# Three of the weight loads issued as 120 rows and 8 rows in a hybrid decoder layer on eight cores

### What does this kernel compute?

```python
h = rms_norm(x, norm1_g)
proj = jnp.einsum('bsd,de->bse', h, w_in)
...                                   # gated conv, window attention, gated delta rule -> mix
x = x + jnp.einsum('bse,ed->bsd', mix, w_out)
h2 = rms_norm(x, norm2_g)
hid = jnp.square(jax.nn.relu(jnp.einsum('bsd,df->bsf', h2, w_up)))
return x + jnp.einsum('bsf,fd->bsd', hid, w_down)
```

### Which lines change?

The loads that begin with chunks 144, 200 and 256 (each 1 MB, of the MLP) are issued in two parts: rows 120 to 127 first, with a semaphore `eight_rows` of their own, then rows 0 to 119 with the load's usual semaphore. TensorE waits for both before it reads chunk 144, 200 or 256. Ahead of the second and third of these loads the sync queue waits until the 8 rows of the one before have landed. Bytes, slots and order of the loads stay as they are.

```diff
@@ -44,6 +44,7 @@
 FIRST_PAIR, LAST_PAIRS = 12, 6
+BY_FIFTEEN = (144, 200, 256)
@@ -312,6 +313,7 @@
         half_loaded, last_half = sem("half_loaded"), sem("last_half")
+        eight_rows = sem("eight_rows")
@@ -570,6 +572,13 @@
                     source = weights[first * size:(first + n) * size]
+                    if c in BY_FIFTEEN:
+                        to, of = slots(c, n).rearrange("p u j n -> p (u j n)"), source.rearrange("(p x) -> p x", p=P)
+                        if BY_FIFTEEN.index(c) > 0:
+                            sp.wait_ge(eight_rows, 16 * BY_FIFTEEN.index(c))
+                        sp.dma_start(to[P - 8:P], of[P - 8:P]).then_inc(eight_rows, 16)
+                        sp.dma_start(to[0:P - 8], of[0:P - 8]).then_inc(raw_loaded[u % FLYING], 16)
+                        continue
                     sp.dma_start(slots(c, n).rearrange("p u j n -> p (u j n)"), source.rearrange("(p x) -> p x", p=P)).then_inc(
                         raw_loaded[u % FLYING], 16)
@@ -1326,6 +1335,8 @@
             def landed(c):
                 pe.wait_ge(raw_loaded[LOAD_OF[c] % FLYING], raw_value(c))
+                if c in BY_FIFTEEN:
+                    pe.wait_ge(eight_rows, 16 * (BY_FIFTEEN.index(c) + 1))
```

### What did one profiled run look like?

How to read it: one execution, slowest core, us unless ns; L and a number is a source line. 1 busy time by engine, 2 the same in 40 slices (tenths; PEclk the granted TensorE clock), 3 DMA queues, 4 the chain that set the end, 5 groups by cost and what they waited for, 6 DMA issues and landing times.

```text
span 529.2 us, 6135 instructions; the slowest of 8 cores (525.5 to 529.2 us)
## 1 busy us (share of the span) xinstructions
PE 457.2 (86%) x2473; PEld 225.0 (43%) x2473; DVE 154.1 (29%) x321; ACT 126.5 (24%) x222; POOL 27.0 (5%) x41
## 2 busy tenths in 40 slices
PE   8999999999999997999999998666766676567667
PEld 7788946787443233655333332221222122122122
DVE  3887744655468995021110000000000000000000
ACT  5874564461414313231010010000000000000000
POOL 2000000000591000000000000000000000000000
PEclk9999999999999997999999999999999999999999
DMA  8999999999999999999999999999999999999994
GB/s 218 336 335 330 337 341 331 340 344 327 336 341 329 345 341 347 338 329 334 344 340 342 339 340 340 339 334 339 339 346 334 342 339 343 329 331 334 341 322 158
DMA packets 27131, 174.56 MB, mean 330 GB/s; under 512 B 3024, under 2 KB 3296, under 8 KB 7648
## 3 DMA queue, kind: packets, MB, share of 16 engines
q1 hardware_dynamic: 26784, 172.60, 96.9%
q10 hardware_dynamic: 320, 1.58, 0.9%
HBM read 173.90 MB, written 0.27 MB: 329 GB/s over the span
## 4 chain that ended last, share of the span: by engine, by line
DMA 55%; PE 31%; DVE 10%; ACT 1%; SPq 1%; issue 1%; POOL 1%; DVEq 0%; ACTq 0%
DMA landing<-in_weights 32%; DMA late_landing<-in_weights 12%; PE main L1319 8%; DMA work_landing<-in_weights 6%; PE main L1312 6%; DMA hi_landing<-in_weights 6%; PE main L1313 6%; PE main L1314 6%; PE side L1539 2%; DVE elim L1200 2%; DVE elim L1196 2%; DVE y L1238 2%; DVE q_all L1147 1%; DVE v_all L1147 1%; POOL du L656 1%
## 5 line engine op out<-in xcount | busy, mean ns | idle before, releaser
L1319 PE MATMUL side<-landing,h_late 128*64 128x512 f32 x264 | 62.9, 600 | 24.2 <-DMA landing<-in_weights 24.2
L1048 DVE TENSOR_TENSOR mix<-q_sq_all 128x256 f32<-128x256 f32 x16 | 6.8, 426 | 246.4 <-ACT q_sq_all L862 246.4
L1312 PE MATMUL main<-w_hi,h_both 128*128 128x512 f32 (+1 forms) x160 | 60.6, 379 | 0.8 <-DVE ring L982 0.6
L1314 PE MATMUL main<-w_hi,h_both 128*128 128x512 f32 (+1 forms) x160 | 59.2, 370 | 0.0
L1319 PE MATMUL main<-landing,mix 128*64 128x512 f32 x212 | 50.9, 601 | 9.1 <-DMA landing<-in_weights 9.0
L869 ACT ACTIVATE tok<-side,rstd 128x512 f32<-128x512 f32 x16 | 11.0, 688 | 183.0 <-PE side L1319 183.0
L1313 PE MATMUL main<-ring,h_both 128*128 128x512 f32 (+1 forms) x144 | 52.9, 367 | 0.0
L1319 PEld LDWEIGHTS side<-landing,h_late 128*64 128x64 f32 x264 | 17.3, 136 | 67.8 <-DMA landing<-in_weights 34.6
L1319 PE MATMUL main<-landing,h_late 128*64 128x512 f32 x184 | 45.6, 616 | 0.0
L963 DVE TENSOR_TENSOR ring<-landing,w_hi 128x1024 fp32r<-128x1024 f32 x25 | 30.2, 1221 | 16.1 <-ACT w_hi L671 16.0
L1312 PEld LDWEIGHTS main<-w_hi,h_both 128*128 128x128 f32 x160 | 30.1, 188 | 8.3 <-issue 3.7
(11 more groups left out here) (281 smaller groups left out, 478.6 us busy)
## 6 DMA issues: line engine op xcount, KB each, us to landing
landing<-in_weights SPq DMA_DIRECT2D x89, 1024.0 KB, 15.5
late_landing<-in_weights SPq DMA_DIRECT2D x24, 1024.0 KB, 15.7
work_landing<-in_weights SPq DMA_DIRECT2D x20, 1024.0 KB, 15.6
hi_landing<-in_weights SPq DMA_DIRECT2D x18, 1024.0 KB, 15.6
landing<-in_weights SPq DMA_DIRECT2D x14, 512.0 KB, 10.0
landing<-in_w_kv SPq DMA_DIRECT2D x4, 544.0 KB, 11.5
landing<-in_weights SPq DMA_DIRECT2D x4, 256.0 KB, 5.4
du<-gate_rows ACTq DMA_DIRECT2D x1, 1024.0 KB, 11.9
```

Source lines behind the costliest of these rows:

```text
L1312: pe.matmul(o, hi, w_h, start=k == 0, stop=False)
L1314: return pe.matmul(o, lo, w_h, start=False, stop=k == KT - 1)
L1319: return pe.matmul(tiles(bank, CT)[rows], left, raw(c)[:, j * CT:(j + 1) * CT], start=first, stop=last)
```

### How long did it take before?

| | before |
|---|---|
| time, median of 3 runs | 529.97 us |
| time of the profiled execution | 531.29 us |
| its span, slowest core (core 1) | 529.2 us |
| spans of the 8 cores | 525.5 to 529.2 us |
| busy TensorE (PE) | 457.2 us, 86% |
| DMA queue of the loads (q1) | 172.60 MB, 96.9% of 16 engines |
| chain that ended last, by engine | DMA 55%, PE 31%, DVE 10% |
| median from issue to landing of a 1 MB load | 15.5 us |

### What did the forecast say?

The prediction took the weight stream, paced by the slowest DMA engine, as the bound. Of at most 3.6 us idle tail it took 2.2 us as gain: 530.0 - 2.2 = 527.8 us, range 526.0 to 530.3.

### Did it help?

The edit cost 1.9% of the run time.

The kernel became slower: 539.38 and 540.65 us against 529.75 us (median of 4 runs, before), a ratio of 1.0194 with a 95% interval of 1.0169 to 1.0219.

A forecast was written before the change was run, and what follows sets the result against it.

The forecast's parts named there:

- The kernel is bound by its weight stream in the MLP.: From 400 to 450 us: DMA share 1.00 at 340 GB/s, while PE is busy 34.03 of 50 us.
- 120 rows go to fifteen engines and 8 rows to eight.: Three changed loads: an issue uses the most engines up to 16 that divide its rows, lowest-numbered first.
- A row costs its engine the same, in whichever part it is: 3.1 us for eight.: Changed loads: at 340 GB/s a 1 MB load costs each engine about 3.1 us for eight rows.
- the spared 9.3 us: Three changed loads: the sixteenth engine gets none of the 120 rows and is spared 3 x 3.1 = 9.3 us.
- the added 1.2 us: Three changed loads: each of the eight engines given the 8 rows gets 3 x 0.39 = 1.2 us more.
- the strongest way to the other side: Kernel end: the late engine is among the eight given extra rows; 1.2 us later, 531.2 us; chance of slower 0.12.
- The extra issue falls into waits.: Sync queue: the extra issue of 0.33 us falls into the queue's waits.
- The engine that is spared is the late one, so the idle tail shrinks.: Last 14 us, 511 to 525 us: sparing the late engine moves the end by at most 3.6 us of idle.
- the gain of 2.2 us: Kernel end: part of the 3.6 us idle, less what the second slowest engine and PE's unbroken work keep.

The follow-up runs named there:

- the run with three places: 64 rows loaded once more ahead of whole loads 176, 216, 256, to three sets of spare partitions, against the kernel before; held up, spans 643.6 to 1152.3 us beside 532.77 us.

### Why was the prediction wrong?

The main cause: the part of 120 rows makes DMA engines write SBUF partitions that, in the loads of 128 rows before and behind it, other engines write. While both kinds are under way most packets take longer: from 322 to 330 us one core moved 207 GB/s at a DMA share of 1.01 where it had moved 336 GB/s at 1.01. Over 28 us from its issue on, each of the three changed loads cost this core 2.7, 2.3 and 4.0 us of the weight stream (306, 312 and 292 GB/s instead of 339 to 341), 9.0 us together, and the core ended 7.2 us later. The mean span of the eight cores grew from 527.3 us (the profiled run before) to 534.0 and 535.6 us in the two runs that took 539.38 and 540.65 us; the time goes by the slowest core, which lost about 10 us (from 529.75 us).

Step by step:

- *The kernel is bound by its weight stream in the MLP.* Right, and it is why most of the loss came through: 7.2 of 9.0 us on the core above.
- *120 rows go to fifteen engines and 8 rows to eight.* Right. 7 more packets for each changed load are 15 + 8 - 16 completion writes. By the Trainium skill (DMA: Bandwidth & Descriptors, "Why a DMA increments its semaphore by 16 and not by 1") that is what 120 and 8 rows lead to; the trace agrees.
- *A row costs its engine the same, in whichever part it is: 3.1 us for eight.* This is the step that failed. The prediction priced bytes per engine, and let only the spared 9.3 us and the added 1.2 us into the account. The same bytes took 1.6 times as long (336 / 207) for some 8 us at the second changed load, with no engine idle. No term of the sum stood for it, and the strongest way to the other side, a late engine among the eight, had only 531.2 us, which already lay outside the stated range (up to 530.3).
- *The extra issue falls into waits.* Right. With the same loads in two parts of 128 rows and half the columns each, the same semaphores and waits, the time stayed at 530.44 against 530.65 us.
- *The engine that is spared is the late one, so the idle tail shrinks.* Not borne out. Over the 14 us before the last half chunk's multiplication the DMA share was 0.75 to 0.86 on the eight cores before and 0.70 to 0.78 after; the idle time per engine grew from 2.0 to 3.5 us to 3.1 to 4.2 us. With the 8 rows left out altogether, so that no engine should have more work than before, the share there was 0.68 to 0.75. Even with the three loads split by columns, where no engine is spared and nothing dips, it was 0.73 to 0.81, so the shrinking that was forecast shows nowhere, and part of the growth is what runs differ by. Whether the three dips made new lags, or the late engine was never the sixteenth, stays open; no row names an engine. So the gain of 2.2 us in the sum has no run that shows it.

What the dips aren't, by the runs: not the split (two parts by columns: no change), not the spared engine or uneven shares (two parts of 64 rows, all sixteen engines alike: ratio 1.0169, 215 GB/s), not the 8 rows (alone, ahead of a whole load: 1.0025, interval 0.9992 to 1.0059; one row for each of eight engines is too little to tell more), and not mainly how close the partitions of one part lie (parts of 16 rows to consecutive partitions or 7 apart, with the same reads: 1.0118 and 1.0098). What they are was shown by three sets of extra transfers, each of 64 rows on eight engines, that differed in where they wrote (and in their place in the stream, each tried once): 345 GB/s with partitions 0 to 63 in steps of four, 236 GB/s with 64 to 127 in the same steps, 274 GB/s with consecutive ones. One load in sixteen parts of 8 rows bears it out in undisturbed runs: at one and the same load, with the same reads, GB/s divided by the DMA share was 347 to 404 on the eight cores with partitions in steps of four from 0 on, and 186 to 333 with consecutive ones. By the Trainium skill (DMA: Bandwidth & Descriptors, "The descriptor swizzle") the first eight engines are those that serve partitions 0 to 63 in a load of 128 rows, eight each in two groups of four, and each engine then writes behind a port of its own (SBUF — State Buffer, "Door 1: The DMA port swizzle"); the runs fit that in the main, an engine at home costing nothing and one away from home colliding, though the parts of 8 rows that went to 64 to 127 made plain slow packets on four of eight cores only. Which engine carries which row, and the ports themselves, no run here sees, so that the packets are slow because two engines meet at one port is argued, not shown; that the destination partitions decide is shown.

### What carries over to other kernels?

In a stream of 128-row loads, the layout of a transfer is part of its price: splitting by columns cost nothing here (ratio 1.000), splitting by rows takes the engines away from their partitions, and cost one core 2.3 to 4.0 us each time, about as much as one more 1 MB load (3.1 us). Before work is moved between DMA engines, ask not only how many bytes each gets but whose partitions it then writes beside the loads in flight. And when GB/s falls while the DMA share stays at 1, look for slow packets (here a collision), not for a late issue; GB/s divided by the share tells slow packets from idle engines.

### What did the runs show of the hardware that was not expected?

- A dip is followed by a stretch above the usual rate: 408 GB/s over 336 to 342 us on core 7 after, 418 GB/s over 438 to 448 us in the run with three places, where 340 is usual. The stream isn't at the limit of the core's own engines in its usual state. How much comes back differs by core: one core (core 2 after) had all three dips (235 to 246 GB/s), then 402 to 408 GB/s for 8 to 12 us behind each, and ended only 1.2 us later than before. Why, stays open.
- The dip outlasts its load. One load of 3.1 us, dealt otherwise, slows about 8 to 10 us of stream. Engines that are out of step, and so reach it at different times, would explain it; no run shows that.
- In a dip most packets take about twice as long. By the trace's packet records, the median packet of 8 KB took 309 ns from 322 to 330 us on core 7 before and 608 ns after; in the run with three places on core 2 it took 309 ns with partitions 0 to 63 in steps of four, 605 ns with 64 to 127 in these steps and 484 ns with consecutive ones. Twice the time is what two engines in turns at one place would give; that is an inference.
- The dips reach TensorE as well. On core 7 after, it was busy 1.40 of the 4 us from 322 us on, waiting 2.60 us for a load, and was granted half clock (0.50, the 1.2 GHz level) from 326 to 328 us; eight matmul records there took 3.45 us instead of 1.94. By 330 us the clock was back at 1.00.

Core 7 after by stretch of 2 us: us, then the busy time (and count) of TensorE, its weight loads, VectorE, ScalarE and GpSimd, then the granted clock, the DMA share and GB/s:

```profile
322.00:324.00 2.00, 0.51 (x4) 0.00 (x0) 0.00 (x0) 0.00 (x0) 0.00 (x0) 1.00 1.09 217
324.00:326.00 2.00, 0.89 (x4) 0.42 (x6) 0.00 (x0) 0.00 (x0) 0.00 (x0) 0.85 0.98 184
326.00:328.00 2.00, 2.00 (x6) 0.26 (x4) 0.00 (x0) 0.00 (x0) 0.00 (x0) 0.50 0.95 201
```
